# Attention: the block choice in free rows of the second score pass, low key parts in place

## What was changed

The third pass of the scores is gone. The second pass multiplies with other operands from query block 4 on: `kS_choice`, whose 64 rows of a head's own half hold the low key part and of whose other half 32 rows hold the one-hot block marks, and `qS_choice`, whose own half holds the scaled queries and whose other half holds the -1e30 of the blocks not chosen (16 rows for each group, padded to 32). Two key tensors are needed, for even and odd heads. ScalarE makes the copies beside certain heads. GpSimd clears the other halves and marks the blocks once, in the first group. The low key parts now overwrite the keys in `kT`; the space of the old one-hot tensor, and its fill on GpSimd in the projection stage, are gone. The third part of each group's splits stands 8 heads earlier.

```diff
-FT_AT, KT_AT, V_AT, SEL_AT, ONEHOT_AT, VC_AT = 68, 116, 148, 164, 166, 174
+FT_AT, KT_AT, V_AT, SEL_AT, CHOICE_AT, VC_AT = 68, 116, 148, 164, 166, 174
+SEL_ROWS = 32
...
-        pool.wait_ge(hidden_done, 2)
-        nc.gpsimd.memset(nsa.onehot[:], 0.0).then_inc(onehot_filled, 1)
-        pool.wait_ge(onehot_filled, 1)
-        nc.gpsimd.affine_select(
-            out=nsa.onehot[:].rearrange("r g (j k) -> r g j k", k=SLC_LEN),
...
-            last = nc.tensor.transpose(banks[0:GROUPS * NSLC, 4, x * P:(x + 1) * P], sel[:, x].rearrange("p g j -> p (g j)"),
+            last = nc.tensor.transpose(banks[:, 4, x * P:(x + 1) * P], sel[:, x].rearrange("p g j -> p (g j)"),
...
-    kS_lo = chip.at("att_k_lo", 60, [P, 2, T], F32R)
+    k_lo_at = chip.at("att_k_lo", KT_AT, [P, 2, GROUPS, T], F32R)
+    kS_choice = [chip.at(f"att_k_choice{a}", 60 + 4 * a, [P, T], F32R) for a in range(2)]
+    qS_choice = chip.at("att_q_choice", CHOICE_AT, [P, HPG, T - FIRST_SEL * P], F32R)
...
+            def choice_k(part):
+                columns = slice(PARTS[part][0] * P, PARTS[part][1] * P)
+                act.wait_ge(k_lo, g * len(PARTS) + part + 1)
+                for a in range(2):
+                    half = slice(64 * a, 64 * a + 64)
+                    last = nc.scalar.activation(kS_choice[a][half, columns], k_lo_at[half, SLC, g, columns], ACT.Copy)
+                last.then_inc(k_choice, 1)
+            def choice_q(a):
+                rows = slice(64 * a, 64 * a + 64)
+                nc.scalar.activation(qS_choice[rows, a:HPG:2, :], nsa.qT[rows, 2 * g:2 * g + 2, tokens],
+                                     ACT.Copy, scale=SCALE).then_inc(q_choice, 1)
+            def choice_rows(a):
...
+                other = 64 - 64 * a
+                chosen = nsa.selT[SEL_ROWS * g:SEL_ROWS * (g + 1), CHOICE]
+                for h in range(a, HPG, 2):
+                    last = nc.scalar.activation(qS_choice[other:other + SEL_ROWS, h, :], chosen, ACT.Copy)
+                last.then_inc(q_choice, 1)
...
-            return [(0, lambda: round_q(0)), (1, round_k), (2, lambda: round_q(1)), (3, round_v)]
+            first = [(0, lambda: round_q(0)), (1, round_k), (2, lambda: round_q(1)), (3, round_v)]
+            if p == 1:
+                return first + [(4, lambda: choice_k(0)), (5, lambda: choice_k(1))]
+            if p == 2:
+                return (first + [(4, lambda: choice_k(2))] + [(5 + a, lambda a=a: choice_q(a)) for a in range(2)]
+                        + [(7 + a, lambda a=a: choice_rows(a)) for a in range(2)])
+            return first
...
-        beside_head = {at + x: step for (g, p), at in steps_at(57, (3, 24)).items() for x, step in high_parts(g, p)}
+        beside_head = {at + x: step for (g, p), at in steps_at(57, (3, 16)).items() for x, step in high_parts(g, p)}
...
+        constants = {6: (lambda: clear_queries(0), zeroed, 1), 8: (lambda: clear_queries(1), zeroed, 2),
+                     9: (lambda: clear_keys(0), zeroed, 3), 10: (lambda: clear_keys(1), zeroed, 4),
+                     12: (lambda: mark_blocks(0), blocks_marked, 1), 13: (lambda: mark_blocks(1), blocks_marked, 2)}
...
+            if choice:
+                q_low, k_low = qS_choice[:, h, (i - FIRST_SEL) * P:(i - FIRST_SEL + 1) * P], kS_choice[h % 2]
+            else:
+                q_low, k_low = q, k_lo_at[:, branch, g, :]
...
                 nc.tensor.matmul(out, q, kS_hi[:, branch, at:end], start=True, stop=False)
-                last = nc.tensor.matmul(out, q, kS_lo[:, branch, at:end], start=False,
-                                        stop=not (diagonal or oldest or choice))
-                if choice and at < i * P:
-                    width = min(end, i * P) - at
-                    last = nc.tensor.matmul(out[:, 0:width], nsa.selT[:, i * P:(i + 1) * P], nsa.onehot[:, g, at:at + width],
-                                            start=False, stop=not diagonal)
+                last = nc.tensor.matmul(out, q_low, k_low[:, at:end], start=False, stop=not (diagonal or oldest))
```

More of the change, by code:

```diff
@@ L1654, in __init__ @@
         self.v = chip.at("v_tok", V_AT, [P, NT, 2 * KVW])
-        self.selT = chip.at("selT", SEL_AT, [GROUPS * NSLC, T], BF16)
-        self.onehot = chip.at("onehot", ONEHOT_AT, [GROUPS * NSLC, GROUPS, T], BF16)
+        self.selT = chip.at("selT", SEL_AT, [GROUPS * SEL_ROWS, T], BF16)
         self.p_cmp_stored = [chip.nc.alloc_semaphore(name=f"p_cmp_stored{b}") for b in range(2)]
@@ L1854, in nsa_projection_stage @@
     stored = nsa.p_cmp_stored
-    kc_zeroed, onehot_filled, onehot_made = sem("kc_zeroed"), sem("onehot_filled"), sem("onehot_made")
+    kc_zeroed, sel_zeroed = sem("kc_zeroed"), sem("sel_zeroed")
     importance_zeroed, importance_done, step, chosen, sel_turned, sel_kept = (
@@ L1877, in nsa_projection_stage @@
     top, den, inv = (chip.at(f"cmp_{n}", 204 + j * 0.1875, [P, RING, HEADS]) for j, n in enumerate(("top", "den", "inv")))
-    score, sel = (chip.at(f"cmp_{n}", 204.75 + j, [P, CHOICES, GROUPS, NSLC]) for j, n in enumerate(("score", "sel")))
-    best = chip.at("cmp_best", 206.75, [P, CHOICES, GROUPS, 8])
+    score = chip.at("cmp_score", 204.5625, [P, CHOICES, GROUPS, NSLC])
+    sel = chip.at("cmp_sel", 205.5625, [P, CHOICES, GROUPS, SEL_ROWS])
+    best = chip.at("cmp_best", FT_AT + 44, [P, CHOICES, GROUPS, 8])
     banks = chip.banks
@@ L1925, in _ @@
         proj.gpsimd(pool, masks)
-        pool.wait_ge(hidden_done, 2)
-        nc.gpsimd.memset(nsa.onehot[:], 0.0).then_inc(onehot_filled, 1)
-        pool.wait_ge(onehot_filled, 1)
-        nc.gpsimd.affine_select(
-            out=nsa.onehot[:].rearrange("r g (j k) -> r g j k", k=SLC_LEN),
-            in_=nsa.onehot[:].rearrange("r g (j k) -> r g j k", k=SLC_LEN), compare_op=ALU.not_equal, fill=1.0,
-            base=0, pattern=[[-NSLC, GROUPS], [-1, NSLC], [0, SLC_LEN]], channel_multiplier=1).then_inc(onehot_made, 1)
         proj.low_key(pool, 1)
@@ L2039, in _ @@
         act.wait_ge(sel_turned, 1)
-        nc.scalar.activation(nsa.selT[:, FIRST_SEL * P:T], banks[0:GROUPS * NSLC, 4, :], ACT.Copy).then_inc(sel_kept, 1)
+        nc.scalar.activation(nsa.selT[:, FIRST_SEL * P:T], banks[:, 4, :], ACT.Copy).then_inc(sel_kept, 1)
     @block.vector
@@ L2050, in then @@
             dve.wait_ge(step, steps[0])
+        nc.vector.memset(sel[:], 0.0).then_inc(sel_zeroed, 1)
         nc.vector.memset(kc[:], 0.0).then_inc(kc_zeroed, 1)
@@ L2097, in select @@
             dve.wait_ge(importance_done, CHOICES)
+            dve.wait_ge(sel_zeroed, 1)
             quads = imp[:].rearrange("p t g (j c) -> p (t g) j c", c=4)
@@ L2113, in select @@
                 for g in range(GROUPS):
-                    last = nc.vector.match_replace(sel[:, x, g, :], best[:, x, g, :], score[:, x, g, :], 1e30)
+                    last = nc.vector.match_replace(sel[:, x, g, 0:NSLC], best[:, x, g, :], score[:, x, g, :], 1e30)
             then(last)
-            nc.vector.tensor_scalar(sel[:], sel[:], 1e29, NEG, ALU.is_lt, ALU.mult).then_inc(chosen, 1)
+            nc.vector.tensor_scalar(sel[:, :, :, 0:NSLC], sel[:, :, :, 0:NSLC], 1e29, NEG, ALU.is_lt, ALU.mult).then_inc(chosen, 1)
         for s in range(NT + 2):
@@ L2157, in nsa_attention_stage @@
     turned, hi_done, lo_done, multiplied = (sem(n) for n in ("turned", "hi_done", "lo_done", "multiplied"))
+    q_choice, k_choice, zeroed, blocks_marked = (sem(n) for n in ("q_choice", "k_choice", "zeroed", "blocks_marked"))
     pool_go, pe_go = sem("pool_go"), sem("pe_go")
@@ L2163, in nsa_attention_stage @@
     kS_hi = chip.at("att_k_hi", 52, [P, 2, T], F32R)
-    kS_lo = chip.at("att_k_lo", 60, [P, 2, T], F32R)
+    k_lo_at = chip.at("att_k_lo", KT_AT, [P, 2, GROUPS, T], F32R)
+    kS_choice = [chip.at(f"att_k_choice{a}", 60 + 4 * a, [P, T], F32R) for a in range(2)]
+    qS_choice = chip.at("att_q_choice", CHOICE_AT, [P, HPG, T - FIRST_SEL * P], F32R)
+    CHOICE = slice(FIRST_SEL * P, T)
     vS = chip.at("att_v", 100, [P, 2, NT, P], F32R)
@@ L2273, in round_v @@
                 last.then_inc(v_hi, 1)
+            def choice_k(part):
[10 more added lines that the diff above has]
+            def choice_rows(a):
+                if g == 0 and a == 0:
+                    act.wait_ge(zeroed, 4)
+                other = 64 - 64 * a
[3 more added lines that the diff above has]
+                last.then_inc(q_choice, 1)
             if p == 0 and g:
                 return [(0, lambda: round_q(0)), (1, lambda: round_q(1)), (3, round_k), (5, round_v)]
-            return [(0, lambda: round_q(0)), (1, round_k), (2, lambda: round_q(1)), (3, round_v)]
+            first = [(0, lambda: round_q(0)), (1, round_k), (2, lambda: round_q(1)), (3, round_v)]
[5 more added lines that the diff above has]
+            return first
         for _, step in high_parts(0, 0):
@@ L2318, in low_k, with clear_keys, clear_queries, mark_blocks @@
             pool.wait_ge(k_hi, g * len(PARTS) + p + 1)
```

(31 more changed lines are left out.)

## What the kernel has to compute

```python
score = jnp.where(valid, imp + jnp.where(forced, FORCE_SCORE, 0.0), -FORCE_SCORE)
_, sel = lax.top_k(score, n_sel)                       # n_sel = 8 of 16 blocks
...
kg = gather(ks_blocks, sel_b)                          # keys of the chosen blocks
vg = gather(vs_blocks, sel_b)
smask = (kpos <= tq[None, None, :, None])[:, :, None]
s_s = jnp.einsum('bqghd,bgqkd->bghqk', qblk, kg) * scale
p_s = masked_softmax(s_s, smask).astype(vg.dtype)
o_s = jnp.einsum('bghqk,bgqkd->bqghd', p_s, vg)
# window branch: the same with the last 512 keys
o = (gates[..., 0:1] * o_cmp + gates[..., 1:2] * o_slc + gates[..., 2:3] * o_win).astype(x.dtype)
return o.reshape(B, T, NSA_HEADS * DH) @ w_out
```

## Where the time went without the edit

| | |
|---|---|
| median of three runs | 3020.28 us (3019.76 to 3022.72) |
| profiled execution, its own time | 3014.32 us |
| its span | 3012.6 us |
| attention stage | about 317 to 875 us |
| busy in 317 to 875 us: PE, DVE, ACT, POOL | 515.05, 442.18, 400.42, 234.51 us |
| busy over the span: PE, DVE, ACT, POOL | 94%, 50%, 45%, 43% |

### One profiled run, no edit

The page is one execution under the profiler, slowest core; times in us unless marked ns, Lnnn a source line. Parts: engine busy times, 40 slices in busy tenths (PEclk is TensorE's granted clock), DMA queues, the critical chain, the costliest instruction groups (busy, mean ns, idle before and its releaser), DMA issues. The chain is left out here.

```text
span 3012.6 us, 36136 instructions
## 1 busy us (share of the span) xinstructions
PE 2823.7 (94%) x13510; PEld 2265.2 (75%) x13510; DVE 1515.9 (50%) x1876; ACT 1347.2 (45%) x2083; POOL 1282.2 (43%) x776
## 2 busy tenths in 40 slices
PE   7999698989989799999999799999998999999998
PEld 5898466666657688888787587788777788887877
DVE  2005778788766555544555311321465455555544
ACT  3223677677755544444343322311354444443332
POOL 1304534343434566665444222011433766663532
PEclk9999899999999999999999899999999999999999
DMA  3101100000014222222545211433643222223553
GB/s 143 42 29 42 32 6 10 8 10 8 8 66 146 72 93 79 81 83 91 193 138 193 92 62 59 156 122 115 227 158 128 78 84 84 81 80 129 178 179 122
DMA packets 122954, 279.39 MB, mean 93 GB/s; under 512 B 41954, under 2 KB 58658, under 8 KB 115746
## 3 DMA queue, kind: packets, MB, share of 16 engines
q1 hardware_dynamic: 122788, 277.18, 27.3%
HBM read 216.39 MB, written 60.75 MB: 92 GB/s over the span
## 5 line engine op out<-in xcount | busy, mean ns | idle before, releaser
L663 POOL TENSOR_TENSOR ffn_down_w_lo<-ffn_down_raw_w,ffn_down_w_hi 128x1024 fp32r<-128x1024 f32 x88 | 213.4, 2428 | 293.3 <-ACT ffn_down_w_hi L530 293.1
L1189 PE MATMUL banks<-seven,up_z_hi 128*128 128x512 f32 x1056 | 326.7, 390 | 10.7 <-ACT up_h_v L997 8.8
L702 DVE TENSOR_TENSOR ffn_down_p_lo<-ffn_down_raw_p,ffn_down_p_hi 128x512 fp32r<-128x512 f32 x88 | 207.3, 2362 | 194.5 <-ACT ffn_down_p_hi L535 194.3
L1189 PEld LDWEIGHTS banks<-seven,up_z_hi 128*128 128x128 f32 x1056 | 197.3, 188 | 56.1 <-ACT up_h_v L997 13.0
L1189 PE MATMUL banks<-seven,up_x_hi 128*128 128x512 f32 x704 | 222.4, 398 | 13.5 <-DVE seven L737 10.6
L2385 DVE TENSOR_TENSOR att_pT_lo<-banks,att_pT_hi 128x512 fp32r<-128x512 f32 (+1 forms) x296 | 202.2, 689 | 64.1 <-ACT att_pT_hi L2302 50.0
L829 PE MATMUL banks<-ffn_down_w_hi,ffn_down_p_hi 128*128 128x512 f32 x704 | 218.4, 392 | 14.0 <-DVE ffn_down_p_lo L702 10.4
L2302 ACT ACTIVATE att_pT_hi<-banks 128x512 fp32r<-128x512 f32 (+1 forms) x296 | 175.8, 596 | 114.6 <-PE banks L2465 113.1
L829 PE MATMUL banks<-ffn_down_w_hi,ffn_down_p_lo 128*128 128x512 f32 x704 | 217.6, 390 | 0.0
L829 PE MATMUL banks<-ffn_down_w_lo,ffn_down_p_hi 128*128 128x512 f32 x704 | 217.5, 390 | 0.0
L1189 PE MATMUL banks<-seven,up_y_hi 128*128 128x512 f32 x704 | 216.9, 389 | 0.6 <-DVE seven L758 0.6
(11 more groups left out here) (331 smaller groups left out, 6904.4 us busy)
## 6 DMA issues: line engine op xcount, KB each, us to landing
up_raw<-in_ffn_w_up SPq DMA_DIRECT2D x44, 1024.0 KB, 4.9
ffn_down_raw_w<-in_ffn_w_down SPq DMA_DIRECT2D x88, 512.0 KB, 3.6
gated<-up_cg SPq DMA_DIRECT2D x44, 512.0 KB, 2.6
ffn_down_raw_p<-gated SPq DMA_DIRECT2D x88, 256.0 KB, 3.7
sg_down_raw_w<-in_sg_w_out SPq DMA_DIRECT2D x32, 512.0 KB, 3.7
out_raw_w<-in_nsa_w_out SPq DMA_DIRECT2D x16, 512.0 KB, 3.8
ffn_down_x<-x_mid SPq DMA_DIRECT2D x16, 512.0 KB, 4.2
v_raw<-in_sg_w_v SPq DMA_DIRECT2D x16, 512.0 KB, 3.6
```

The lines of the kernel that those rows point to most:

```text
L663: self.nc.gpsimd.tensor_tensor(self.w_lo[s][:], self.raw_w[j % 2][:], self.w_hi[s][:].bitcast(F32), ALU.subtract).then_inc(self.w_lo_done, 1)
L702: self.nc.vector.tensor_tensor(lo[:], self.p_raw(j), hi[:].bitcast(F32), ALU.subtract).then_inc(self.p_lo_done, 1)
L1189: last = nc.tensor.matmul(self.bank(n, bank), a[:, k, :], self.seven.factor(product, part, k), start=(first and k == 0 and x == 0), stop=( ...
```

## Measured

The kernel needs nearly the same time, 0.36% less.

| | before | after |
|---|---|---|
| median | 3019.97 us (3017.18 to 3022.72, 20 runs) | 3007.42 us (3002.70 to 3018.93, 20 runs) |
| ratio to before | | 0.9964, 95% interval 0.9957 to 0.9971 |
| profiled execution, its own time | 3014.32 us | 3012.42 us |
| its span | 3012.6 us | 3010.7 us |
| busy in 317 to 883 us: PE, DVE, ACT, POOL | 522.38, 447.10, 404.17, 234.67 us | 494.87, 451.89, 432.28, 240.52 us |

The change makes the kernel 12.6 us faster by the medians, 0.42%. The ratio in the table puts it at 0.36%, 10.9 us (0.29% to 0.43%). The two profiled executions differ by 1.9 us only: that of before is quicker than each of its 20 timed runs, that of after is 5 us slower than its median. In these two traces the attention stage ends 7.8 us earlier after the change, and what comes behind it, which the change does not touch, is 5.9 us shorter in the trace of before.

What follows compares the result with a forecast made beforehand. The prediction took TensorE to bound the attention stage: 33 us kept from the removed pass, minus 9 for ScalarE's copies, minus 3 for GpSimd's clears and masks, gives 21 us faster, 2999 us, range 2984 to 3011.

Steps and rivals of the forecast that it cites:

- TensorE bounds the stage, and 44 us of it go, of which three quarters are kept, 33 us.: Attention stage: removing 112 bf16 passes frees some 44 us of TensorE, about 28 plus 16; three quarters, 33 us, shorten the path.
- 0.36 us of the 0.96: Selection head, one chunk's three passes: 0.36 us of their 0.96 us is a weight load not brought forward.
- ScalarE's copies take 7 to 8 us a group, of which 2 to 3 are exposed, 9 us in all.: Each head group: added key, query and choice copies on ScalarE, 30 us in all, charged at minus 9 us.
- GpSimd's four clears and two masks cost 3 us.: Early in the first group, once: four clears and two block masks, about 1 us each, charged at 3 us.
- The old mask on GpSimd was off the path.: Projection stage: the old mask, 4.07 us, was off the path, so dropping it gives nothing.
- The way to a slower end, copies that delay every head, 3030 us.: Each group: ScalarE's copies between exponentials delay every head, VectorE eats the gain: 3030 us; slower by over 0.2% given 0.04.

## Looking back

### Why the prediction was right in direction and range, and too large in size

Measured are 12.6 us (3019.97 to 3007.42 us); forecast were 21 us (2999 us, range 2984 to 3011). The main cause of the outcome: taking the third pass out of the scores is worth 34.1 us, and the work that takes its place gives back 21.6 us, of which 12.2 are ScalarE's copies in the last three of the four head groups. These are differences of medians, each good to some 2 to 4.5 us.

- *TensorE bounds the stage, and 44 us of it go, of which three quarters are kept, 33 us.* Right in mechanism and in the product; the two factors were each a little off and made up for it. With the pass left out and nothing else changed the kernel took 2984.61 us against 3018.73. TensorE was busy 40 us less in the attention stage, and the stage ended 32 us earlier, four fifths of it. A chunk's (512 keys of a head's scores) three passes took 0.96 us and its two take 0.46. The prediction read 0.36 us of the 0.96 as a weight load that was not brought forward; that stretch overlaps with matmuls, and the lines give another split: 0.23 us for the pass's columns, and 0.27 us because neither the bf16 load nor the fp32 load behind it starts ahead, which stretches all three passes to 0.32 us each. Part of what is lost is seen in TensorE's waits for the exponential that frees a score bank, 18.8 us in that kernel against 12.7 before.
- *ScalarE's copies take 7 to 8 us a group, of which 2 to 3 are exposed, 9 us in all.* The amount was right, 7.3 us a group. The exposed share is the term that was mis-sized most. With the copies made in the first group only, the kernel took 2993.93 us, 24.8 us under its before, where the whole change is 12.6: 12.2 us for three groups, 4.1 us each. The traces of the two kernels, one slower and one quicker than its median, even differ by 21.1 us, 7.0 each. In the stretch where nine pieces of work (splits and copies) stand beside nine heads in a row ScalarE was busy 16.18 of 16.80 us, and TensorE 12.13; yet that stretch has 6.9 of the 21.1 us, and the rest lies in the steps around it. Placement is the smaller part: with the copies spread over more heads and the splits back in their old place the kernel took 3002.02 us, some 4 us better. The splits moved eight heads earlier, alone and with the third pass still there, cost 4.7 us (3023.47 against 3018.73).
- *GpSimd's four clears and two masks cost 3 us.* Too low for the place where they stand: the first three blocks end 7.8 us late. The clears account for 4.6 us of the first block's step, which ends with ScalarE's copy of that block's result: moved to the stage's start, they let TensorE begin 2.3 us later and that step still end 1.4 us earlier (2.3 us, with a later stage start taken off). The key copies of the first blocks and the moved splits are left for the rest; they were not taken out one by one. GpSimd was busy 234.51 of the stage's 558 us before, but its scalings stand in a chain, head by head, and the four clears of 0.95 us between them were paid in full. Part of the price is TensorE's clock: its mean is 0.50 from 336 to 341 us, where TensorE is busy 2.52 of 5 us, and in the kernel before it was 1.00 from 331 us to the end of that step. With the clears at the stage's start the kernel took 3010.60 us (its before 3020.18), no better as a whole.
- *The old mask on GpSimd was off the path.* Right, as far as the traces resolve: the attention stage starts at the same time with and without it (ScalarE's first copy at 318.64 and 318.69 us). Over all kernels timed here it starts at 318.50 to 319.61 us with the mask (three traces) and at 318.49 to 320.09 us without (five).
- *The way to a slower end, copies that delay every head, 3030 us.* It did not come: the four blocks with shortened selection heads together gained 7.5 to 7.8 us in every group, and the delays stayed around the copies.
- *What the prediction did not have: the clock.* Behind stretches in which TensorE waits, its granted clock is at the lower of its two levels for a while, and the changed kernel has more such stretches. Windows of before and then of after, the end of group 2 and start of group 3:

```profile
740.00:790.00 50.00, 42.46 (x233) 29.56 (x231) 41.50 (x100) 37.95 (x98) 25.17 (x32) 0.93 0.05 11
```

```profile
740.00:790.00 50.00, 40.97 (x188) 28.85 (x188) 36.88 (x85) 38.79 (x90) 21.50 (x29) 0.80 0.05 11
```

The mean of the granted clock, as a share of 2.4 GHz, is 0.80 and not 0.93: some of the stretch ran at 1.2 GHz. Over 317 to 883 us it is 0.97 before and 0.94 after. Windows of 5 us in the same stretch of after show what came first, a TensorE that was busy 2.97 of 5 us:

```profile
740.00:745.00 5.00, 2.97 (x17) 2.44 (x17) 3.77 (x14) 4.01 (x13) 3.09 (x7) 0.89 0.12 27
745.00:750.00 5.00, 4.52 (x15) 2.84 (x14) 2.97 (x8) 2.82 (x9) 1.29 (x3) 0.50 0.00 0
```

The first block's step took 6.08 us in group 2 and 9.43 us in group 3 of the same trace of after, with the same instructions. (The Trainium skill, "TensorE: Matmul & The Clock Gate", part 1 on the clock gate, has the clock follow how busy TensorE has recently been; the trace agrees, in that the slow stretches follow its idle ones.) At a mean clock of 1.00 that step takes 6.06 to 6.08 us, at 0.78 it took 7.65 and at 0.53 it took 9.43. So in this one step the clock cost 1.6, 0 and 3.4 us, 5.0 of the 21.1 us between the two traces. It is not the copies' alone: with the third pass merely left out the same step once took 7.64 us at 0.78. How much of the other steps' loss is clock and how much plain waiting was not separated: no run held the clock fixed.

By medians the account is 34.1 - 12.2 (copies in groups 1 to 3) = 21.9 us, and from there to 12.6 it is 9.3 us for the first group and the moved splits. The traces do not close it. Between the kernel with the third pass merely left out and the changed kernel with its copies in the first group only, the medians differ by these 9.3 us and the ends of the attention stage by 3.3 us: the second is 8.8 us late after three blocks and regains 5.7 us around the starts of the later groups, where its splits stand earlier. So the moved splits, which cost a little with the third pass in place, seem not to cost there once it is gone. The forecast was 8.4 us too large because the copies and the first group were both underrated; how this divides between the two is known only to a few us.

That the new second pass costs something by itself is ruled out: with the clears at the stage's start, the splits in their old place and the copies in the first group only, the kernel took 2993.36 us (its before 3020.18), and the steps with selection heads were to 0.03 us those of the kernel with the third pass merely left out.

### What to carry to other kernels

A bf16 pass among fp32 ones cost more than its columns here, 0.50 us a chunk for a pass of 0.23, because neither its own weight load nor the next one started ahead: look at the distance from start to start, of the neighbours too. No run made the third pass in fp32, so that the type is the reason is read from the loads and was not tested. When work moves from the bounding engine to one that is 70% busy, read that engine's load in the stretch where the work will stand, and not its mean; of 7.3 us of copies between the links of a chain 4.1 us were paid by the medians and 7.0 by the traces. And count the clock: behind a stall the same step took 9.43 us in place of 6.08.

### What the runs showed of the hardware that was not expected

The bf16 weight load (93 ns) is half as long as the fp32 one (187 ns) and is still the dearer one here. It starts only with its own matmul, whether an fp32 matmul stood before it (384 times) or a bf16 one (48 times), often 0.28 to 0.36 us after the load before it; an fp32 load behind an fp32 matmul often starts one matmul ahead (by more than 0.12 us 743 times of 1287), and one behind a bf16 matmul at most 0.12 us. And the changed kernel scatters more from run to run: 3002.70 to 3018.93 us, where before it was 3017.18 to 3022.72. The mean granted clock of these runs goes with it, 0.975 in the fastest and 0.966 in the slowest. With the third pass merely left out four runs already spread over 8.7 us (2979.34 to 2988.01).
